# Three token transposes moved into the NSA in-projection, and the ring slots of the sample's sliding-window values exchanged

## Chip, core and metric

The kernel runs on one core of one Trainium2 chip. The metric is the device time of one launch in microseconds (us), the median of several runs.

## What is computed

One inference step of a decoder trunk of four layers, for a prompt of 256 tokens and 8 samples of one token each, all in 32-bit floats. The layers' token mixers are: 0 native sparse attention (NSA), 1 HGRN2, 2 Mamba-2 SSD, 3 NSA again; each is followed by a squared-ReLU MLP. What the change touches is in NSA, that is in layers 0 and 3:

```python
def _nsa_compress(kv_pad, cmp_pos, w1, w2):       # 16-token chunks of the cached keys (r=0) and values (r=1)
    chunks = kv_pad[:, :, :2].reshape(b, n_chunks, CMP_STRIDE, 2, NSA_KV_HEADS, NSA_HEAD_DIM)
    ...
    pa = jnp.einsum('bnlrkd,rlde->bnrke', chunks, w1[:, :CMP_STRIDE])
    pb = jnp.einsum('bnlrkd,rlde->bnrke', chunks, w1[:, CMP_STRIDE:])
    hidden = jax.nn.gelu(pa[:, :-1] + pb[:, 1:] + pos_bias[:, None, :])
    out = jnp.einsum('bnrke,ref->bnrkf', hidden, w2)

# a sample's query attends to: compressed blocks, selected blocks of the 1024 cached tokens, 512 window rows
past = kv_pages[page_table].reshape(b, past_len, 4, NSA_KV_HEADS, NSA_HEAD_DIM)
kv_w_all = jnp.concatenate([win_buf, kv_win.astype(win_buf.dtype)], axis=1)
o = (gates[:, :, 0, ..., None] * o_cmp + gates[:, :, 1, ..., None] * o_sel
     + gates[:, :, 2, ..., None] * o_win)
return o.reshape(b, t, NSA_Q_W).astype(dtype) @ w_out
```

## The kernel before

Each engine has its own program, written out by hand in order; semaphores ("signals") join them, and a barrier of all engines stands at the end of each stage. Weights are streamed in units of 128 x 8 x 512 floats (2 MB) through `ring`, four slots in SBUF; unit u goes to slot u mod 4, and `issue` (line L352) sends it from the SP queue once `w_used` says that the slot's last unit is done with. The other large buffer is `arena`, which each stage cuts up anew.

An NSA layer has five stages, of which four matter here.

**In-projection** (`nsa_in_parts`). PE makes 17 products of the normed tokens with five weight units; ACT moves them to SBUF (`in_taken`). In layer 0 this stage runs inside the first stage of the program and also holds eight units of layer 0's modulation weights (`products`, numbers 4 to 9, then 10 and 11): PE multiplies a unit (L371), DVE copies the product to `ada_tmp` (`move`, L1158), PE turns that (`turn`, L1058), DVE adds a bias (`add`, L380). Layer 0 also flips the position-bias matrices in `bias_skew`, which lies in the arena at columns 20912 to 25008; ACT's queue stores them to DRAM (L1127, 2 MB, counted by `bias_kept`). In both layers the POOL queue meanwhile gathers the cached pages of the first two samples (group 0) into the arena, 64 DMAs of 64 KB (L948, `quarter_pages`, counted by `fetched_pool[0]`). At the stage's end PE turns keys (L1117) and DVE copies them (L1192 to L1199).

**Compression** (`stage_nsa_compress`). Five groups g (four pairs of samples, then the prompt), for each keys (r=0) and values (r=1), makes ten steps n; each has four parts j, numbered m = 4n + j. DVE transposes a part's tokens from G[g%2] into `x[:, j]` (`turn(m)`, L1461 or, for the prompt, L1464; `turned`), for j = 1 to 3 it also writes differences into a ring slot (L1472; `differed`), and PE multiplies them by the weights (L1387 to L1402; `product_made`). G[0] lies in the arena, G[1] in ring slots 0 and 1. Group 1 is gathered from the start of this stage, half by SP and half by POOL, 32 DMAs each; groups 2 and 3 follow once `turned` says that the buffer is free. Between groups 1 and 2 SP also loads two bias tables (L1315, L1316). PE starts with a one-column product (L1342) and ten multiplications by ones to keep its clock up (`keep_clock`, L407); before step 1 it makes 16 one-column products (L1345).

**Prompt attention** (`stage_nsa_prompt`) ends with loads of the sample stage's key chunks 0 to 3 into the four ring slots.

**Sample attention** (`stage_nsa_sample`). Six chunks of keys, x = 0 to 5, in ring "slots" x mod 4 of the stage's own numbering: before the change slot i is ring slot (used + 2 + i) mod 4. PE transposes each chunk (L1845; `pt_ready` counts 8 per chunk) and scores it (L1856). SP's program here is one list: values of page 0, key chunk 4 (after `pt_ready` 8) and 5 (after 16), values of pages 1 to 3, the 16 loads of the sliding window's values into slots 0 and 1 (L1811, after 40 and 48), and the two units of the output projection (L352, after 32), which go to slots 2 and 3. PE multiplies the window's values last (L1882), and the next stage begins with the output projection (L2116).

```python
for q in range(2):
    sp.wait_ge(pt_ready.sem, pt_ready.at(40 + 8 * q))
    ...
sp.wait_ge(pt_ready.sem, pt_ready.at(32))
issue(sp, st["used"] + 2)
```

Of the kernel before, what the change touches and what calls it, by code (L numbers as in the profile page):

```python
# [37 lines left out]
KV = 4  # L38
# [19 lines left out]
SLOTS = 4  # L58
# [103 lines left out]
def hybrid_trunk(nc, a, outs, consts, stop=None):  # L162
# [3 lines left out]
    with ctx:  # L166
# [841 lines left out]

        gates_made = signal("gates_made")

        def nsa_in_parts(l, h):
            L = l // 3
            first = l == 0
            p = nsa_places()
            P = p["rest"]
            G = compress_buffers(P)
            wg = P(8, 48)
            n0 = st["used"]
            at = [FIRST.index(("in", u)) for u in range(5)] if first else list(range(5))
# [132 lines left out]
            def dve_part(v):  # L1152
                step = stepper(v, dve_step)

                def move(q):

                    v.wait_ge(w_used.sem, n0 + FIRST.index(("ada", q)) + 1)
                    ada_moved.on(nc.vector.tensor_copy(ada_tmp[:, :], PS[:, 5, 0:128]))  # L1158

                def add(q):  # L1160

                    v.wait_ge(ada_turned.sem, ada_turned.at(q + 1))
                    ada_added.on(ada_bias(0, 6, 0, 4 * q, 16))

                step(nc.vector.memset(p["qpad"].rearrange("p b a c -> p (b a c)"), 0.0))
                nc.vector.memset(p["kc_s"][:, :, :, 63:64], 0.0)
                v.wait_ge(loaded2.sem, loaded2.at(256))
                for j in range(16):
                    weight_position(v, mT_flat[:, 0:2048].rearrange("p (j e) -> p j e", j=16), L, 0, j, cmp_weighted.at(j))
                v.wait_ge(in_taken.sem, in_taken.at(8))  # L1170
                for par2 in range(2):
                    for at2 in range(2):
                        for h2 in range(2):
                            rows = slice(64 * h2, 64 * h2 + 64)
                            dst = p["qpad"][rows, par2::2, at2, par2 * 16 + 8 * at2 + 4 * h2:par2 * 16 + 8 * at2 + 4 * h2 + 4]
                            src = p["qT"][rows, at2, :, SEQ + par2:T:2].rearrange("p g b -> p b g")
                            nc.vector.tensor_copy(dst, src)
                for n in range(8, 17):
                    if n - 1 in products:
                        add(products[n - 1])  # L1180
                    for f in flips.get(n, ()):
                        bias_matrix(v, f)
                    if n in products:
                        move(products[n])
                if first:
                    move(10)
                    add(10)
                    move(11)
                for j in range(4):
                    v.wait_ge(pt_ready.sem, pt_ready.at(j + 1))  # L1190
                    if j < 2:
                        nc.vector.tensor_copy(p["kT_sel"][:, j, :], PS[:, j, 0:T])  # L1192
                    else:
                        for x in range(2):
                            nc.vector.tensor_copy(p["kT_win"][64 - 64 * x:128 - 64 * x, j % 2, :],
                                                  PS[64 * x:64 * x + 64, j, 0:T])
                    nc.vector.tensor_copy(p["kc_s"][:, j % 2, :, 64 + j // 2], PS[:, j, SEQ:T])
                nc.vector.tensor_copy(p["vnew"][:, 0:256], kv[0:NB, 2, 768:1024])
                nc.vector.tensor_copy(p["vnew"][:, 256:512], kv[0:NB, 2, 1280:1536])  # L1199
                if first:  # L1200
                    add(11)
# [32 lines left out]
        def stage_nsa_compress(l):  # L1234
# [16 lines left out]
            last = 4 * len(order)  # L1251
            by_pairs = (1, 2, 3)

            def loaded_group(v, g):

                v.wait_ge(fetched[g % 2].sem, fetched[g % 2].at((0, 512, 512, 1024, 512 + 64)[g]))
                if g < 4:
                    v.wait_ge(fetched_pool[g % 2].sem, fetched_pool[g % 2].at((0, 512, 512, 1024)[g]))
# [25 lines left out]
                    ins = nc.scalar.activation(p["vc_p"][0:N_CMP_P, :], PS[0:N_CMP_P, 3, 0:256], ACT.Copy)  # L1284
                out_taken.on(ins)

            def rows_of(buffer, r, j):


                return buffer.rearrange("p (y t) (r k h d) -> p t r h k y d", t=2, r=2, k=KV, h=2)[:, j // 2, r, j % 2]  # L1290

            def columns_of(j):


                return x[:, j, :].rearrange("p (o b y) -> p y o b", o=4, b=2)

            def shifted(j):


# [7 lines left out]
            with nc.Block() as block:  # L1307
                @block.sync
                def _(sp):
                    loaded2.on(sp.dma_start(w2, a["nsa_cmp_w2"][L].rearrange("r e f -> e r f")), 16)  # L1310
                    quarter_pages(sp, mybir.EngineType.SP, fetched, L, 1, G, 0)

                    sp.wait_ge(stored.sem, stored.at(0))
                    near, bcmp = prompt_bias(p)
                    bias_near.on(sp.dma_start(near, bias_mats[:, :, 0:GRP, :]), 16)  # L1315
                    bias_near.on(sp.dma_start(bcmp, bias_cmp), 16)  # L1316
                    for g in (2, 3):

                        sp.wait_ge(turned.sem, turned.at(8 * (g - 1)))
                        quarter_pages(sp, mybir.EngineType.SP, fetched, L, g, G, 0)  # L1320
                    sp.wait_ge(bias_near.sem, bias_near.at(32))
                    sp.wait_ge(turned.sem, turned.at(24))
                    src = kv_p[L, 0].rearrange("(c i t) r k d -> i c t (r k d)", i=4, t=2)
                    for i in range(4):
                        fetched[0].on(sp.dma_start(G[0][32 * i:32 * i + 32, 0:2, :], src[i, :, :, 0:512]), 16)
                    for b in range(NB):
                        stored2.on(sp.dma_start(win_s[L, b, 0:WIN - 1], a["cache_nsa_win"][L, b, 1:WIN]), 16)

                @block.gpsimd
                def _(gp):  # L1330
                    for g in (1, 2, 3):
                        if g > 1:
                            gp.wait_ge(turned.sem, turned.at(8 * (g - 1)))
                        quarter_pages(gp, mybir.EngineType.Pool, fetched_pool, L, g, G, 1)

                @block.tensor
                def _(pe):
# [81 lines left out]
                    for n in range(len(order)):  # L1419
                        if n == 1:  # L1420
                            pe.wait_ge(loaded.sem, loaded.at(256))
                            position(1)
                        for j in range(4):

                            if n < cached:
                                if j in by_pairs:
                                    pe.wait_ge(differed.sem, differed.at(3 * n + by_pairs.index(j) + 1))
                                else:
                                    pe.wait_ge(turned.sem, turned.at(4 * n + j + 1))
                                product_made.on(cached_product(n, j))  # L1430
                            else:
                                pe.wait_ge(turned.sem, turned.at(4 * n + j + 1))
                                product_made.on(prompt_product(n, j))
                            if j == 1 and n:
                                out(n - 1)
# [3 lines left out]
                def _(v):  # L1439
# [11 lines left out]
                    def turn(m):  # L1451
# [6 lines left out]
                        if m >= 4:  # L1458
                            v.wait_ge(product_made.sem, product_made.at(m - 3))
                        if n < cached:  # L1460
                            ins = nc.vector.transpose(columns_of(j), rows_of(G[g % 2], r, j))  # L1461
                        else:
                            dst = x[:, j, 0:128].rearrange("p (u y q) -> p y q u", u=2, q=16)
                            ins = nc.vector.transpose(dst, rows_of(G[g % 2], r, j)[:, :, 0, :])  # L1464
# [2 lines left out]
                    def differences(m):  # L1467


                        j = m % 4  # L1470
                        v.wait_ge(turned.sem, turned.at(m + 1))
                        differed.on(nc.vector.tensor_tensor(delta[:, j, :].rearrange("p (a n) -> p a n", a=2), shifted(j),  # L1472
                                                            bc(x[:, j, 512:1024], 1, 2), ALU.subtract))

# [7 lines left out]
                    v.wait_ge(loaded2.sem, loaded2.at(0))  # L1482
                    turn(0)
                    sum_weights(0)
                    turn(1)
                    position(0)
                    for m in range(1, last):
                        n, j = divmod(m, 4)
                        if m + 1 < last:
                            turn(m + 1)  # L1490
                        if n < cached and j in by_pairs:
                            differences(m)
# [40 lines left out]
        def sample_places(l):  # L1533
# [16 lines left out]
            d["new"] = m[:, 1350:1606].rearrange("p (a n) -> p a n", a=2)  # L1550
            d["pn"] = m[0:NB, 1606:1862]
            d["imp"] = m[:, 1862:1926]
            d["slots"] = [ring[:, (st["used"] + 2 + i) % SLOTS, :, :].rearrange("p k n -> p (k n)") for i in range(SLOTS)]
            d["K"] = [x.rearrange("p (c j n) -> p c j n", c=4, j=4) for x in d["slots"]]
            d["vw"] = [x.rearrange("p (j c b n) -> p j c b n", j=2, c=4, b=2) for x in d["slots"][0:2]]
            return d

        k_chunks = [(0, 2), (1, 2), (0, 0), (1, 0), (0, 1), (1, 1)]
# [214 lines left out]
        def stage_nsa_sample(l):  # L1773
# [19 lines left out]
            with nc.Block() as block:  # L1793
                @block.sync
                def _(sp):
# [7 lines left out]
                        key_pages(sp, l, x)  # L1803
                    values(1, 4)
                    for q in range(2):
                        sp.wait_ge(pt_ready.sem, pt_ready.at(40 + 8 * q))
                        for c in range(4):
                            for s in range(2):
                                src = a["cache_nsa_win"][L, 2 * c + s, 256 * q:256 * q + 256, 1]\
                                    .rearrange("(i p) k d -> p i (k d)", p=128)  # L1810
                                fetched_w.on(sp.dma_start(vw[q][:, :, c, s, :], src), 16)  # L1811

                    sp.wait_ge(pt_ready.sem, pt_ready.at(32))
                    issue(sp, st["used"] + 2)

                @block.tensor
                def _(pe):
# [1664 lines left out]
```

## Time and profile before

| what | value |
|---|---|
| median of 3 runs | 2507.48 us (2502.42 to 2513.97) |
| the profiled execution, its own time | 2507.33 us |
| its span in the trace | 2505.7 us |
| mean granted TensorE clock | 0.939 of full speed |
| busy: PE, PEld, DVE, ACT, POOL | 2372.7, 2002.1, 1292.7, 647.6, 188.6 us |
| the four stages named above, layer 0, from the trace | in-projection to 169.97 us, compression from there to about 294, sample attention 380.19 to 453.33 |

Busy time is the union of an engine's instructions. Times in a row of the trace count from the span's start; PE is the matmul side of TensorE, PEld its weight loads, SPq and ACTq the DMA queues of SyncE and ScalarE. What stands in square brackets at a row's end is how long the engine had been idle before it, and what it waited for.

### The profile page before, as it was taken

How to read it: one execution, taken by the hardware profiler on the slowest of the kernel's cores; microseconds unless marked ns; L12 is line 12 of the kernel's file. 1: busy time of each engine (PE TensorE's matmuls, PEld its weight loads, DVE VectorE, ACT ScalarE, POOL GpSimd, SP SyncE). 2: the span in 40 equal slices, each digit the busy share in tenths (PEclk: the TensorE clock that was granted, in tenths of full speed). 3: DMA queues.
4: the chain of work that ended last, by engine and by line, in shares of the span. 5: the costliest groups of instructions: out<-in, count | busy, mean ns of one | idle time of the engine just before them, and what ended most of it. 6: DMA issues, size and time to landing. Idle time of an engine off the chain costs nothing. (4 is left out here: it accounts for less than half of the span.)

```text
span 2505.7 us, 45103 instructions
## 1 busy us (share of the span) xinstructions
PE 2372.7 (95%) x18686; PEld 2002.1 (80%) x18686; DVE 1292.7 (52%) x2074; ACT 647.6 (26%) x1603; POOL 188.6 (8%) x346
## 2 busy tenths in 40 slices
PE   8999998899999888999999999999999998989998
PEld 6568765699987767999888856799996787648998
DVE  2237674366552383665443277076551686526565
ACT  1101372211022342210232195122011115522200
POOL 0245000000000010000000011000005520000000
PEclk8999898999999978999999857999999898999999
DMA  9886727956644318566534244666563675393440
GB/s 347 273 251 166 227 81 244 354 209 225 243 154 153 101 50 295 202 241 231 179 133 138 71 118 146 238 255 227 212 214 110 179 223 163 96 308 135 169 168 18
DMA packets 295776, 472.72 MB, mean 189 GB/s; under 512 B 22428, under 2 KB 120749, under 8 KB 295094
## 3 DMA queue, kind: packets, MB, share of 16 engines
q1 hardware_dynamic: 265714, 432.98, 50.7%
q0 software_dynamic: 10240, 20.99, 3.1%
q10 hardware_dynamic: 19618, 15.86, 2.1%
q8 instruction: 148, 2.42, 0.4%
q14 instruction: 56, 0.46, 0.1%
HBM read 448.72 MB, written 38.04 MB: 194 GB/s over the span
## 5 line engine op out<-in xcount | busy, mean ns | idle before, releaser
L632 PE MATMUL PS<-hT,ring 128*128 128x132 f32 x2048 | 249.6, 277 | 6.8 <-DVE hT L757 4.2
L632 PEld LDWEIGHTS PS<-hT,ring 128*128 128x128 f32 x2048 | 238.3, 190 | 12.0 <-issue 11.3
L632 PE MATMUL PS<-mT,arena 128*128 128x132 f32 x1536 | 184.6, 276 | 0.0
L632 PEld LDWEIGHTS PS<-mT,arena 128*128 128x128 f32 x1536 | 178.7, 190 | 0.0
L2688 PE MATMUL PS<-hT,ring 128*128 128x264 f32 x768 | 172.7, 386 | 0.1
L2688 PEld LDWEIGHTS PS<-hT,ring 128*128 128x128 f32 x768 | 145.1, 190 | 24.9 <-issue 0.4
L769 DVE TENSOR_TENSOR arena<-arena,PS 128x264 f32<-128x264 f32 x224 | 89.6, 426 | 131.1 <-PE PS L632 129.9
L948 POOL DMA_DIRECT2D arena<-in_cache_nsa_kv x192 | 97.4, 507 | 493.2 <-issue 438.8
L632 PE MATMUL PS<-arena,ring 128*128 128x132 f32 x1024 | 126.9, 277 | 0.0
L632 PE MATMUL PS<-hT,arena 128*128 128x132 f32 x1024 | 125.7, 276 | 0.0
L632 PE MATMUL PS<-mT,ring 128*128 128x132 f32 x1024 | 125.7, 276 | 0.0
L632 PEld LDWEIGHTS PS<-arena,ring 128*128 128x128 f32 x1024 | 120.1, 190 | 2.4 <-issue 2.4
L716 ACT ACTIVATE arena<-arena 128x528 f32<-128x528 f32 x64 | 41.1, 642 | 312.0 <-DVE arena L769 312.0
L632 PEld LDWEIGHTS PS<-hT,arena 128*128 128x128 f32 x1024 | 120.5, 190 | 0.3
L632 PEld LDWEIGHTS PS<-mT,ring 128*128 128x128 f32 x1024 | 120.2, 190 | 0.0
L441 DVE TENSOR_SCALAR mT<-mT,coef_post 128x256 f32<-128x256 f32 x64 | 20.1, 351 | 156.4 <-ACT mT L395 156.3
L2116 PE MATMUL PS<-hT,ring 128*128 128x264 f32 x384 | 90.8, 392 | 4.9 <-PEq L1793 3.6
L1092 PE MATMUL PS<-ring,hT 128*128 128x512 f32 x192 | 87.4, 612 | 4.9 <-DMA ring<-in_nsa_w_in 4.9
L721 ACT ACTIVATE hT<-PS 128x264 f32<-128x264 f32 x8 | 3.1, 391 | 338.1 <-PE PS L632 338.1
L2116 PEld LDWEIGHTS PS<-hT,ring 128*128 128x128 f32 x384 | 73.9, 193 | 18.2 <-issue 5.4
L2180 PE MATMUL PS<-hT,ring 128*128 128x264 f32 x384 | 85.9, 386 | 0.1
L2180 PEld LDWEIGHTS PS<-hT,ring 128*128 128x128 f32 x384 | 72.8, 190 | 13.0 <-issue 0.6
(502 smaller groups left out, 4346.0 us busy)
## 6 DMA issues: line engine op xcount, KB each, us to landing
arena<-in_w_ada SPq DMA_DIRECT2D x36, 2048.0 KB, 12.1
ring<-in_w_mlp_in SPq DMA_DIRECT2D x32, 2048.0 KB, 8.9
ring<-in_w_mlp_out SPq DMA_DIRECT2D x32, 2048.0 KB, 8.3
ring<-in_w_ada SPq DMA_DIRECT2D x12, 2048.0 KB, 18.3
ring<-in_ssd_w_in SPq DMA_DIRECT2D x12, 2048.0 KB, 8.0
ring<-in_nsa_w_in SPq DMA_DIRECT2D x10, 2048.0 KB, 9.0
ring<-in_cache_nsa_kv SPq DMA_DIRECT2D x128, 128.0 KB, 3.7
ring<-in_hg_w_in SPq DMA_DIRECT2D x8, 2048.0 KB, 7.9
```

The lines of the kernel that those rows point to most:

```text
L441: nc.vector.tensor_scalar_mul(mT[:, t, 0:SEQ], mT[:, t, 0:SEQ], coef_post[:, t, 0:1])
L632: ins = nc.tensor.matmul(PS[:, bank, at:at + HALF], lhs[:, k, p * 128:(p + 1) * 128], rhs[:, k, :], start=opens and k == 0, stop=closes an ...
L716: step(nc.scalar.activation(x, x, ACT.Relu))
L721: mlp_copied.on(nc.scalar.activation(n1, both(0), ACT.Copy))
L769: mlp_sums.on(nc.vector.tensor_tensor(dst, x, y, ALU.add))
L948: done[g % 2].on(engine.dma_start(G[g % 2][32 * i + b:32 * i + 32:2, 2 * q:2 * q + 2, :], part.rearrange("g c t r n -> (g c) t (r n)")), 16)
L1092: ins = nc.tensor.matmul(PS[:, n % 4, :], hT[:, k, m * 128:(m + 1) * 128], w[:, k, :], start=k == 0, stop=k == 7)
L2116: ins = nc.tensor.matmul(PS[:, 4 * h + m, 0:T], w[:, k, m * 128:(m + 1) * 128], src[:, 8 * d + k, :], start=d == 0 and k == 0, stop=d == d ...
L2180: ins = nc.tensor.matmul(PS[:, n % 4, 0:T], w[:, k, m * 128:(m + 1) * 128], hT[:, k, :], start=k == 0, stop=k == 7)
L2688: ins = nc.tensor.matmul(PS[:, n % 4, 0:T], w[:, k, m * 128:(m + 1) * 128], hT[:, k, :], start=k == 0, stop=k == 7)
```

## The change

Two things. First, DVE's transposes of parts j = 1, 2, 3 of step 0 (group 0, keys) leave the compression stage and stand in the in-projection, ahead of the copy of modulation product 10 in layer 0 and ahead of the key copies in layer 3. They wait for all of group 0's gather, and in layer 0 for the stored bias matrices, since x lies where those lay. Part 0 stays, since the gate weights `wg` lie in its place. Second, the sample stage's slots are numbered from ring slot `used`, the window's values go to slots 2 and 3 after `pt_ready` 24 and 32, and the two output weights to slots 0 and 1, one after `pt_ready` 40 and one after 48.

```diff
@@ nsa_in_parts
+            tokens = Place(P.at)(4, 1024)
...
                 if first:
+                    v.wait_ge(bias_kept.sem, bias_kept.at(32))
+                v.wait_ge(fetched_pool[0].sem, fetched_pool[0].at(1024))
+                for j in EARLY:
+                    turned.on(nc.vector.transpose(columns_of(tokens, j), rows_of(G[0], 0, j)))
+                if first:
                     move(10)
                     add(10)
                     move(11)
@@ stage_nsa_compress
+            def turned_to(m):
+                return turned.at(1 if m in (0, *EARLY) else m + 1 - len(EARLY))
...
-                        sp.wait_ge(turned.sem, turned.at(8 * (g - 1)))
+                        sp.wait_ge(turned.sem, turned_to(8 * (g - 1) - 1))
...
                     turn(0)
                     sum_weights(0)
-                    turn(1)
                     position(0)
                     for m in range(1, last):
                         n, j = divmod(m, 4)
-                        if m + 1 < last:
+                        if m + 1 < last and m + 1 not in EARLY:
                             turn(m + 1)
@@ sample_places
-            d["slots"] = [ring[:, (st["used"] + 2 + i) % SLOTS, :, :].rearrange("p k n -> p (k n)") for i in range(SLOTS)]
+            d["slots"] = [ring[:, (st["used"] + i) % SLOTS, :, :].rearrange("p k n -> p (k n)") for i in range(SLOTS)]
-            d["vw"] = [x.rearrange("p (j c b n) -> p j c b n", j=2, c=4, b=2) for x in d["slots"][0:2]]
+            d["vw"] = [x.rearrange("p (j c b n) -> p j c b n", j=2, c=4, b=2) for x in d["slots"][2:4]]
@@ stage_nsa_sample
-                        sp.wait_ge(pt_ready.sem, pt_ready.at(40 + 8 * q))
+                        sp.wait_ge(pt_ready.sem, pt_ready.at(24 + 8 * q))
...
-                    sp.wait_ge(pt_ready.sem, pt_ready.at(32))
-                    issue(sp, st["used"] + 2)
+                    for i in range(2):
+                        sp.wait_ge(pt_ready.sem, pt_ready.at(40 + 8 * i))
+                        issue(sp, st["used"] + 1 + i)
```

VectorE's order at the end of layer 0's in-projection, before the change (L1158 is the copy of a modulation product, L380 its bias, L1192 the first key copy):

```order
L380 TENSOR_TENSOR mod<-PS,par 128x36 [waits ada_turned]
L1158 COPY ada_tmp<-PS 128x128 [waits w_used]
L380 TENSOR_TENSOR mod<-PS,par 128x36 [waits ada_turned]
L1158 COPY ada_tmp<-PS 128x128 [waits w_used]
L1192 COPY arena<-PS 128x264 [waits pt_ready]
```

and of the changed kernel, where those lines are L1171, L380 and L1210:

```order
L380 TENSOR_TENSOR mod<-PS,par 128x36 [waits ada_turned]
L1202 STREAM_TRANSPOSE arena<-arena 128x128x8 [waits fetched_pool0,bias_kept]
L1202 STREAM_TRANSPOSE arena<-arena 128x128x8 x2
L1171 COPY ada_tmp<-PS 128x128 [waits w_used]
L380 TENSOR_TENSOR mod<-PS,par 128x36 [waits ada_turned]
L1171 COPY ada_tmp<-PS 128x128 [waits w_used]
L1210 COPY arena<-PS 128x264 [waits pt_ready]
```

Three transposes now stand between the bias of product 9 and the copy of product 10. VectorE's order at the start of layer 0's compression, before:

```order
L1461 STREAM_TRANSPOSE arena<-arena 128x128x8 [waits fetched_pool0,fetched0,loaded2]
L1449 TENSOR_TENSOR ring<-mT 128x2x384
L1461 STREAM_TRANSPOSE arena<-arena 128x128x8
L1443 COPY arena<-PS 128x1 [waits aux_ready]
L1461 STREAM_TRANSPOSE arena<-arena 128x128x8
L1472 TENSOR_TENSOR ring<-arena 128x1024 [waits turned]
L1461 STREAM_TRANSPOSE arena<-arena 128x128x8
L1472 TENSOR_TENSOR ring<-arena 128x1024 [waits turned]
L1461 STREAM_TRANSPOSE arena<-arena 128x128x8 [waits product_made]
```

and now:

```order
L1474 STREAM_TRANSPOSE arena<-arena 128x128x8 [waits fetched_pool0,fetched0,loaded2]
L1462 TENSOR_TENSOR ring<-mT 128x2x384
L1456 COPY arena<-PS 128x1 [waits aux_ready]
L1486 TENSOR_TENSOR ring<-arena 128x1024 x2
L1474 STREAM_TRANSPOSE arena<-arena 128x128x8 [waits product_made]
```

Three transposes are gone from between the first one and the one of step 1, which waits for PE's first product. SyncE's order at the end of the sample stage, layer 0, before:

```order
L1811 DMA ring<-in_cache_nsa_win 128x2x256 [waits pt_ready]
L1811 DMA ring<-in_cache_nsa_win 128x2x256 x7
L1811 DMA ring<-in_cache_nsa_win 128x2x256 [waits pt_ready]
L1811 DMA ring<-in_cache_nsa_win 128x2x256 x7
L352 DMA ring<-in_nsa_w_out 128x8x512 [waits w_used,pt_ready]
L352 DMA ring<-in_nsa_w_out 128x8x512 [waits w_used]
```

and now:

```order
L1824 DMA ring<-in_cache_nsa_win 128x2x256 [waits pt_ready]
L1824 DMA ring<-in_cache_nsa_win 128x2x256 x7
L1824 DMA ring<-in_cache_nsa_win 128x2x256 [waits pt_ready]
L1824 DMA ring<-in_cache_nsa_win 128x2x256 x7
L352 DMA ring<-in_nsa_w_out 128x8x512 [waits w_used,pt_ready] x2
```

No DMA changes its place in the list; only the counts waited for and the slots differ.

## Rows read from the trace of the kernel before

**Rows 1.** Engine line of the page: busy us, share, instructions.
```profile
PE 2372.7 (95%) x18686; PEld 2002.1 (80%) x18686; DVE 1292.7 (52%) x2074; ACT 647.6 (26%) x1603; POOL 188.6 (8%) x346
```
**Rows 2.** Waits for each other, PE, layer 0's compression, 169.9 to 294 us.
```profile
PE PS L1387 <- DVE ring L1472: 2.5, 1, 2.5
PE PS L1342 <- PEq L3207: 2.4, 1, 2.4
```
**Rows 3.** The same, layer 3's compression, 1957.9 to 2082 us.
```profile
PE PS L1342 <- PEq L3386: 2.6, 1, 2.6
PE PS L1387 <- DVE ring L1472: 2.3, 1, 2.3
```
**Rows 4.** Timeline of layer 0's compression: start, length, engine, line, tiles, count.
```profile
169.97 1.94 DVE L1461 STREAM_TRANSPOSE arena<-arena 128x1024 f32<-128x1024 f32 x1 [0.42 <-PEq L3207]
...
170.44 4.61 PE L407 MATMUL PS<-ones 128*128 128x256 f32 x10
...
190.73 0.16 DVE L1443 COPY arena<-PS 128x1 f32<-128x1 f32 x1 [1.71 <-PE PS L1345]
...
226.79 1.92 DVE L1461 STREAM_TRANSPOSE arena<-arena 128x1024 f32<-128x1024 f32 x1 [4.90 <-DMA arena<-in_cache_nsa_kv]
...
229.69 3.66 DVE L1461 STREAM_TRANSPOSE arena<-arena 128x1024 f32<-128x1024 f32 x2
```
**Rows 5.** Timeline of SyncE's DMA queue in the same stage.
```profile
170.95 26.07 SPq L948 DMA_DIRECT2D ring<-in_cache_nsa_kv  x32
197.08 0.57 SPq L1315 DMA_DIRECT2D arena<-bias_matrices  x1
197.70 0.46 SPq L1316 DMA_DIRECT2D arena<-bias_matrices  x1
198.70 25.75 SPq L948 DMA_DIRECT2D arena<-in_cache_nsa_kv  x32
224.97 25.52 SPq L948 DMA_DIRECT2D ring<-in_cache_nsa_kv  x32
```
**Rows 6.** Timeline, all engines, end of layer 0's in-projection.
```profile
151.36 2.31 POOL L948 DMA_DIRECT2D arena<-in_cache_nsa_kv  x4 [0.40 <-issue]
...
152.42 1.93 PE L371 MATMUL PS<-ring,cT 128*32 128x128 f32 x64
...
154.41 0.29 DVE L1158 COPY ada_tmp<-PS 128x128 f32<-128x128 f32 x1 [3.44 <-PE PS L371]
...
158.75 0.33 PE L1058 MATMUL PS<-wide,ada_tmp 128*128 128x128 f32 x1
...
161.69 3.62 PE L371 MATMUL PS<-ring,cT 128*32 128x128 f32 x64 [2.61 <-DMA ring<-in_w_ada]
```
**Rows 7.** Line L948, issues starting 153.1 to 153.4 us: the in-projection's last.
```profile
L948 POOL DMA_DIRECT2D arena<-in_cache_nsa_kv x1: 504/504/504, 153.2 to 153.2; - x1
...
DMA to landing us min/median/max: 8.4/8.4/8.4
```
**Rows 8.** Line L948, issues starting 1928 to 1929 us (layer 3's last); line L1127.
```profile
DMA to landing us min/median/max: 2.1/2.2/2.3
...
L1127 ACTq DMA_DIRECT2D bias_matrices<-arena x1: 348/348/348, 141.6 to 141.6; - x1
...
DMA to landing us min/median/max: 13.2/13.2/13.2
```
**Rows 9.** Timeline, layer 3's in-projection: POOL's last gather and DVE's next work.
```profile
1919.20 9.56 POOL L948 DMA_DIRECT2D arena<-in_cache_nsa_kv  x16 [0.75 <-issue]
...
1953.93 0.43 DVE L1192 COPY arena<-PS 128x264 f32<-128x264 f32 x1 [49.83 <-PE PS L1117]
```
**Rows 10.** Timeline, layer 0's sample attention, SyncE's queue and PE.
```profile
420.44 2.17 PE L1856 MATMUL PS<-arena 128*32 128x512 f32 x16
...
428.67 9.70 SPq L1811 DMA_DIRECT2D ring<-in_cache_nsa_win  x16
...
444.90 5.34 PE L1882 MATMUL PS<-ring,arena 128*32 128x512 f32 x32 [2.42 <-DMA ring<-in_cache_nsa_win]
```
**Rows 11.** Stretches: length, busy us of each engine, clock, DMA share, GB/s.
```profile
159.00:161.60 2.60, 0.08 (x1) 0.00 (x0) 0.20 (x1) 0.19 (x2) 0.00 (x0) 1.00 1.02 350
...
163.00:165.30 2.30, 2.30 (x45) 1.86 (x38) 0.00 (x0) 0.00 (x0) 0.00 (x0) 0.53 0.54 201
```

More of the change, by code:

```diff
@@ L1009, in hybrid_trunk, with rows_of, columns_of @@
         gates_made = signal("gates_made")
+        def rows_of(buffer, r, j):
+            return buffer.rearrange("p (y t) (r k h d) -> p t r h k y d", t=2, r=2, k=KV, h=2)[:, j // 2, r, j % 2]
+        def columns_of(x, j):
+            return x[:, j, :].rearrange("p (o b y) -> p y o b", o=4, b=2)
+        EARLY = (1, 2, 3)
         def nsa_in_parts(l, h):
@@ L1285, in compressed @@
                 out_taken.on(ins)
[L1287 to L1295, printed above, removed]
             def shifted(j):
@@ L1317, in _ @@
                     for g in (2, 3):
-                        sp.wait_ge(turned.sem, turned.at(8 * (g - 1)))
+                        sp.wait_ge(turned.sem, turned_to(8 * (g - 1) - 1))
                         quarter_pages(sp, mybir.EngineType.SP, fetched, L, g, G, 0)
                     sp.wait_ge(bias_near.sem, bias_near.at(32))
-                    sp.wait_ge(turned.sem, turned.at(24))
+                    sp.wait_ge(turned.sem, turned_to(23))
                     src = kv_p[L, 0].rearrange("(c i t) r k d -> i c t (r k d)", i=4, t=2)
@@ L1332, in _ @@
                         if g > 1:
-                            gp.wait_ge(turned.sem, turned.at(8 * (g - 1)))
+                            gp.wait_ge(turned.sem, turned_to(8 * (g - 1) - 1))
                         quarter_pages(gp, mybir.EngineType.Pool, fetched_pool, L, g, G, 1)
@@ L1428, in _ @@
                                 else:
-                                    pe.wait_ge(turned.sem, turned.at(4 * n + j + 1))
+                                    pe.wait_ge(turned.sem, turned_to(4 * n + j))
                                 product_made.on(cached_product(n, j))
                             else:
-                                pe.wait_ge(turned.sem, turned.at(4 * n + j + 1))
+                                pe.wait_ge(turned.sem, turned_to(4 * n + j))
                                 product_made.on(prompt_product(n, j))
@@ L1460, in turn @@
                         if n < cached:
-                            ins = nc.vector.transpose(columns_of(j), rows_of(G[g % 2], r, j))
+                            ins = nc.vector.transpose(columns_of(x, j), rows_of(G[g % 2], r, j))
                         else:
@@ L1470, in differences @@
                         j = m % 4
-                        v.wait_ge(turned.sem, turned.at(m + 1))
+                        if m not in EARLY:
+                            v.wait_ge(turned.sem, turned_to(m))
                         differed.on(nc.vector.tensor_tensor(delta[:, j, :].rearrange("p (a n) -> p a n", a=2), shifted(j),
```

## The prediction

> **What bounds the kernel now.** I read the page first: PE is busy for 95% of the span [rows 1], so an edit on another engine counts only where PE waits for that engine. The change touches three kinds of place, each in layer 0 and in layer 3, and I took them one by one with the waits, the timeline and the landing times.
>
> *Compression.* The list of PE's waits shows, beside the stage's opening barrier, one wait of any size in either layer: 2.5 us in layer 0 [rows 2], 2.3 us in layer 3 [rows 3]. The timeline says where it is: DVE's transpose of group 2 starts at 226.79 after 4.90 us of idleness that ended with the gather [rows 4], and PE needs the differences made behind it. At the opening, where the change takes three transposes from DVE, PE is busy without a gap: its ten clock-keeping products run from 170.44 to 175.05, while DVE's first transpose is done at 171.91 [rows 4]. So DVE is ahead of PE there, and PE sets the pace until group 2. What sets group 2's arrival is SyncE's queue: 32 issues from 170.95, two bias tables, 32 issues from 198.70 to 224.45, each piece right behind the last [rows 5]. It has no gap in which it could wait for a transpose.
>
> *In-projection, layer 0.* PE goes from the turn of modulation product 10 at 158.75 to product 11 at 161.69, held 2.61 us by that product's weights [rows 6]. DVE copied product 10 at 154.41, 4.3 us before PE needed the copy [rows 6].
>
> *Sample attention.* PE waits 2.42 us for the sliding window's values [rows 10]. SyncE issues them from 428.67 on, 16 in 9.70 us, while PE had transposed its last key chunk before the 16 scores at 420.44 [rows 10].
>
> **The change, part by part.**
>
> *Three transposes out of compression.* One transpose alone is 1.94 us, and two in a row take 3.66 [rows 4], so DVE is relieved of about 3.66 + 1.94 - 0.1 = 5.5 us in each of the two layers. None of it is on the path. PE's first product needs the transpose that stays; the next need differences that DVE can only make earlier than now. The relief also ends quickly: the copy at 190.73 waited 1.71 us for PE's one-column products [rows 4], and from there DVE's times are as before. SyncE's wait for part 7 comes behind the bias tables, and POOL's starts from the same moment as before. Group 2 lands as late as it did, counted from the stage's start. Gain: 0 in both layers. Bounds: nothing below 0 in cost, and at best the whole 5.5 us a layer.
>
> *Three transposes into layer 3's in-projection.* POOL's last gather is issued by 1928.76, and lands 2.1 to 2.3 us after its issue [rows 8, 9]; DVE's next work is at 1953.93 after 49.83 us of idleness [rows 9]. From about 1931 to 1937 the transposes are covered, with 17 us to spare. Cost 0. Without that cover it would be 5.5 us.
>
> *The same in layer 0.* Here the place matters. The three stand ahead of the copy of product 10, and wait for two things. The bias store is issued at 141.6 and takes 13.2 [rows 8], so it is there at 154.8. POOL's last gather is issued at 153.2, and lands 8.4 us later, at 161.6 [rows 7]; the DMA engines are full, their share 1.02 just before [rows 11]. Now step by step: transposes 161.6 to 167.1 (5.5); the copy of product 10 takes 0.29 [rows 6], to 167.3 with a little overlap; PE's turn needs this copy, and product 11 starts some 0.2 after that turn begins, at 167.5 in place of 161.69. That is +5.8 us. Behind it the chain is the same: product 11, turns of keys, DVE's key copies, the barrier. One small term more: product 11 ran at the lower of the two clock levels (1.2 of 2.4 GHz), granted 0.53 after 2.6 us without work [rows 11]: its 64 matmuls took 3.62 us against 1.93 at the full level [rows 6]. PE will now have been idle for some 8.5 us ahead of it, so it is slow from its first matmul, twice 1.93 = 3.86, +0.2. Sum for layer 0: +6.0 us. The near bound is no cost at all: were the landing the 2.2 us of layer 3 [rows 8], the copy would be done by 161.2, and PE waits until 161.69 anyway. The far bound is a landing at the store's 13.2 [rows 8], 4.8 later: +10.8. I take 8.4, because it is this very DMA, and no traffic ahead of it changes.
>
> *Clock behind the gap.* The stage's ten clock-keeping products took 4.61 us [rows 4], 0.46 each, already at the lower level, so a PE that comes in colder cannot be slower there, only slow for longer. The Trainium skill, "TensorE: Matmul & The Clock Gate" (section on what is actually happening), says that idleness puts the clock at half and that sustained activity gives it back at a moment that shifts from run to run. The trace agrees with the two levels (0.53 at 163 us, 1.00 before); how far the moment shifts no row here shows. By the rule at its worst the sum would be that of the low-clock rival below; by the rows it is 6.0, and I stay with the rows.
>
> *Slots and counts of the sample stage.* SyncE's list of DMAs keeps its order. The counts waited for were all reached when SyncE came to them: the last chunk was transposed by 420.44, and the first window load is issued at 428.67 [rows 10]. The 16 issues are back to back, so the queue's own work ahead of them sets their time, not `pt_ready`. Counts 24 and 32 instead of 40 and 48 release nothing, and the output weights, now after 40 and 48, find these passed too. Another slot holds the same bytes. Gain 0, cost 0; bounds: -2.42 us a layer (the whole wait at the window's values [rows 10]), two layers -4.9.
>
> **Sum.** 0 + 0 + 0 + 6.0 + 0 = +6.0 us on the profiled execution's own 2507.33, which is 0.15 below the median of the runs, so 2513.4 us: 0.24% more.
>
> **The rivals.**
>
> *The relief counts (faster).* DVE would be what PE waits for at the opening of compression, and 5.5 us are won in each layer: 2507.5 - 11.0 + 6.0 = 2502.5 with layer 0's cost, 2496.5 without. For it: DVE works without a gap from 169.97. Against it: no wait of PE on DVE at that place in either layer [rows 2, 3].
>
> *The window's values come earlier.* 2507.5 + 6.0 - 4.9 = 2508.6. Against it: the SyncE queue is never held by the counts [rows 10].
>
> *No cost.* The gather lands by 156, or PE's order gives more room than I see: 2507.5. For it: 2.2 us is what the same DMA takes on a quiet queue [rows 8]. Against: it took 8.4 here.
>
> *The clock stays low (slower).* After the 8.5 us gap PE runs the rest of the in-projection and the opening of compression at 1.2 GHz. Work at that level costs as much again; group 2's late arrival gives 2.5 us of slack [rows 2] before it counts. If the low level reached over 9 us of work beyond where it ends now, the price would be 9 - 2.5 = 6.5, and with 6.0 the sum 12.5: 2520. Against it: the same stage opens after a pause today and has its clock back within ten products.
>
> The change does what it says: the transposes do move, and in the sample stage it says little.
>
> **How the numbers follow.** A measurement of this kernel can tell about 0.5%, 12.5 us, from no change. My forecast (+4 to +9 us) has 0.72, no cost 0.10, the relief 0.05, the window's values 0.04, the low clock 0.07, and 0.02 for something faster that I do not see. All cases but the low clock and that rest lie within 0.5%. Part of the relief case without cost, and the rest, make 0.04 faster; 0.07 slower; 0.89 the same. The range takes in no cost and, beside it, that three runs of the same kernel lay from 2502.4 to 2514.0: 2503.5 below; above, the bound of +10.8 is 2518.3, so 2519.
>
> **What would show it.** Right: in layer 0 the three transposes start at about 161.6 and PE's product 11 at about 167.5 behind a wait of some 8 us for the copy of product 10; compression opens near 176, and from there to the arrival of group 2 is as long as before, 56.8 us; in layer 3 the in-projection is as long as it was; PE still waits 2.4 us for the window's values. Wrong: transposes that start before 156, a compression stage shorter by over 2 us in either layer, or a window load issued earlier relative to its stage.

## The result, and the profile after

| | before | changed |
|---|---|---|
| median, 19 runs each | 2506.45 us (2497.66 to 2515.81) | 2513.57 us (2503.85 to 2522.46) |
| ratio, changed to before | | 1.0030, 95% interval 1.0018 to 1.0041 |
| profiled execution, its own time | 2507.33 us | 2507.55 us |

The change costs 7.1 us by the medians, 4.5 to 10.3 by the interval: more than nothing, and less than the 0.5% that a measurement of this kernel tells with ease. The forecast was 2513.4. That the two agree within 0.2 us is luck: the kernel before came out 0.9 us below the 2507.33 that the forecast started from, and the difference 1.1 us above the forecast 6.0.

The two profiled executions end within 0.3 us of each other, so their spans do not show the change. Single executions spread by 18 us, and what a profile has to offer here is the length of stretches. The end of layer 0's in-projection in the changed kernel's timeline, all engines (start, length, engine, line, tiles, count, idle time before and what ended it):

```profile
150.26 1.93 PE L371 MATMUL PS<-ring,cT 128*32 128x128 f32 x64
...
152.12 5.15 PE L1119 MATMUL PS<-arena,hT 128*128 128x48 f32 x48
...
159.30 5.38 DVE L1202 STREAM_TRANSPOSE arena<-arena 128x1024 f32<-128x1024 f32 x3 [10.48 <-DMA arena<-in_cache_nsa_kv]
164.54 0.26 DVE L1171 COPY ada_tmp<-PS 128x128 f32<-128x128 f32 x1
...
164.85 0.48 PE L1071 MATMUL PS<-wide,ada_tmp 128*128 128x128 f32 x1 [7.58 <-DVE ada_tmp L1171]
...
165.26 3.64 PE L371 MATMUL PS<-ring,cT 128*32 128x128 f32 x64
...
168.83 2.41 PE L1130 MATMUL PS<-wide,arena 128*128 128x128 f32 x12
...
173.86 0.56 PE L1355 MATMUL PS<-ones,rstd 128*128 128x1 f32 x2 [2.35 <-PEq L3221]
```

This answers to [rows 6]. VectorE sits idle for 10.48 us until the gather has landed, makes the three transposes in 5.38, and only then copies product 10 (L1171); PE waits 7.58 us for that copy. From the start of PE's product 10 (150.26) to its first product of compression (173.86) it is 23.60 us. The same stretch was 170.02 - 152.42 = 17.60 before [rows 6] and this row:

```profile
170.02 0.56 PE L1342 MATMUL PS<-ones,rstd 128*128 128x1 f32 x2 [2.36 <-PEq L3207]
```

The difference is 6.0 us. In the list of PE's waits over the whole changed kernel (waiter, what it waited for, us in total, times, longest) the largest new entry is the last row here; the wait for product 11's weights (2.61 us before, [rows 6]) is gone:

```profile
PE PS L1890 <- DVEq L2022: 8.3, 2, 4.1
PE PS L1071 <- DVE ada_tmp L1171: 7.6, 1, 7.6
```

What was taken out of compression bought nothing. Its opening and the arrival of group 2 in the changed kernel's VectorE timeline, beside [rows 4]:

```profile
173.81 1.94 DVE L1474 STREAM_TRANSPOSE arena<-arena 128x1024 f32<-128x1024 f32 x1 [0.42 <-PEq L3221]
...
176.52 2.33 DVE L1486 TENSOR_TENSOR ring<-arena 128x1024 f32<-128x1024 f32 x2
182.85 1.96 DVE L1474 STREAM_TRANSPOSE arena<-arena 128x1024 f32<-128x1024 f32 x1 [3.99 <-PE PS L1407]
...
194.59 0.16 DVE L1456 COPY arena<-PS 128x1 f32<-128x1 f32 x1 [1.75 <-PE PS L1358]
...
230.40 1.93 DVE L1474 STREAM_TRANSPOSE arena<-arena 128x1024 f32<-128x1024 f32 x1 [4.42 <-DMA arena<-in_cache_nsa_kv]
```

VectorE now waits 3.99 us for PE at the transpose of step 1, where it waited for nothing. Group 2 comes 230.40 - 173.81 = 56.6 us after the stage's first transpose; it was 56.8.

In layer 3 the three transposes lie in idle time, as the changed kernel's timeline shows beside [rows 9]:

```profile
1931.24 5.59 DVE L1202 STREAM_TRANSPOSE arena<-arena 128x1024 f32<-128x1024 f32 x3 [26.39 <-DMA arena<-in_cache_nsa_kv]
1954.67 0.43 DVE L1210 COPY arena<-PS 128x264 f32<-128x264 f32 x1 [17.84 <-PE PS L1130]
```

and in layer 0's sample stage the picture is that of before (SyncE's queue and PE, beside [rows 10]):

```profile
429.89 9.39 SPq L1824 DMA_DIRECT2D ring<-in_cache_nsa_win  x16
439.40 3.38 SPq L352 DMA_DIRECT2D ring<-in_nsa_w_out  x2
...
445.78 5.34 PE L1896 MATMUL PS<-ring,arena 128*32 128x512 f32 x32 [2.30 <-DMA ring<-in_cache_nsa_win]
```

In layer 3 PE's wait for the window's values was 0.26 us in this profile and 2.45 before. One profile is no evidence for the slots here: over the profiles below, this wait for both layers together was 3.6 to 6.2 us with the old slots (4 kernels, 5.0 on average) and 2.4 to 5.0 with the new (9 kernels, 3.9).

The profiled execution had its 6 us given back at places that no edit touches. It began product 10 at 150.26 and not at 152.42, 2.2 us earlier, and layer 0's prompt attention took 379.37 - 298.08 = 81.3 us against 380.19 - 294.37 = 85.8, with the same instructions, at a granted clock of 0.90 of full speed against 0.82. This is one execution's luck and not a gain; the timed runs average over it.

### The profile page after: what moved, and what is told of

Same layout as the page of the kernel before. It is cut to its first block and busy times, and to the rows that moved or that the text cites. A ratio compares the mean times of both kernels' runs of the same rounds, so it can differ in the third digit from the quotient of the medians.

```text
span 2505.9 us, 45106 instructions
## 1 busy us (share of the span) xinstructions
PE 2364.2 (94%) x18686; PEld 1995.8 (80%) x18686; DVE 1293.0 (52%) x2074; ACT 647.3 (26%) x1603; POOL 188.0 (8%) x346
## 5 line engine op out<-in xcount | busy, mean ns | idle before, releaser
L948 POOL DMA_DIRECT2D arena<-in_cache_nsa_kv x192 | 97.0, 505 | 490.9 <-issue 436.3
```

The lines of the kernel that those rows point to most:

```text
L948: done[g % 2].on(engine.dma_start(G[g % 2][32 * i + b:32 * i + 32:2, 2 * q:2 * q + 2, :], part.rearrange("g c t r n -> (g c) t (r n)")), 16)
```

## Experiments

Stretch means from PE's product 10 to its first product of compression, layer 0; compression, from there to PE's first product of prompt attention. Before: 17.6 us, and 124.4 and 124.5 us (layers 0 and 3); changed: 23.6, 124.2 and 122.3. The ratios come from rounds of their own, each with the kernel before in it, and are worked out over these rounds, so a ratio can differ a little from the quotient of two medians.

### The two parts of the change, each alone

`slots_only` is the kernel before with the second part alone:

```diff
-            d["slots"] = [ring[:, (st["used"] + 2 + i) % SLOTS, ...
+            d["slots"] = [ring[:, (st["used"] + i) % SLOTS, ...
-            d["vw"] = [... for x in d["slots"][0:2]]
+            d["vw"] = [... for x in d["slots"][2:4]]
-                        sp.wait_ge(pt_ready.sem, pt_ready.at(40 + 8 * q))
+                        sp.wait_ge(pt_ready.sem, pt_ready.at(24 + 8 * q))
```

with the output weights after 40 and 48, as in the change.

> The change's second part alone: new slots and counts in the sample stage, transposes where they were. If SyncE's list of DMAs and not pt_ready sets its times, the ratio to before is 1.000 within 0.002, the stretch from PE's product 10 to its first product of compression in layer 0 is 17.6 us as before, and PE still waits 2.3 to 2.5 us for the window's values. Rival (the earlier counts help): that wait goes and the sample stage (73.1 us in layer 0) is over 2 us shorter.

Measured: 2502.46 us, ratio 0.9986 (0.9974 to 0.9998); stretch 170.64 - 153.06 = 17.6 us; PE waits 4.5 us for the window's values in the two layers together, 4.9 before. The sample stage of layer 0 took 77.3 us and that of layer 3 75.0, neither shorter than before (73.1 and 74.9). The single waits were 2.67 and 1.82 us, on both sides of the 2.3 to 2.5 expected. The ratio lies within the expected 0.002, though its interval leaves 1.000 out.

`early_only` is the change with the sample stage's part undone.

> The change's first part alone: three transposes early in both NSA layers. By my theory all of the slowdown is here: the stretch from product 10 to compression in layer 0 is 23.6 us (+6.0), compression 124.3 to 124.5 us in both layers as before, time +6 us, ratio 1.0024. Rival (the slots cost something too): less than +6 here and the rest in the other run.

Measured: 2513.2 us, ratio 1.0027 (1.0013 to 1.0042); stretch 178.03 - 154.27 = 23.8 us; compression 123.9 and 123.0. The whole slowdown is in this part. PE's rows in it:

```profile
154.27 1.93 PE L371 MATMUL PS<-ring,cT 128*32 128x128 f32 x64
...
169.38 3.64 PE L371 MATMUL PS<-ring,cT 128*32 128x128 f32 x64
...
178.03 0.56 PE L1355 MATMUL PS<-ones,rstd 128*128 128x1 f32 x2 [2.35 <-PEq L3220]
```

Since the slots alone had come out a little fast, I ran them again.

> The slots-only kernel once more, since its ratio came out at 0.9986 (0.9974 to 0.9998). My theory (the slots do nothing): 1.000 within 0.0015, on the other side of the first value as likely as on the same. Rival (they are worth 3.5 us): 0.9986 again, and somewhere a stretch that is shorter in every such kernel.

Measured: 2503.27 us, ratio 0.9986 (0.9969 to 1.0002). The value is the rival's, and it lies just inside my own 0.0015 too, so the forecasts did not divide well. Two runs point to some 3.5 us of gain. But the rival's second mark, a stretch that is shorter in every such kernel, is not there: the sample stage, which the slots touch most, was 73.5 and 74.5 us here, and over all the profiles it took 75.4 us on average with the old slots (8 stages) and 74.8 with the new (18 stages), where single stages spread from 71 to 78. The whole change against `early_only`, which differ in nothing but the slots, shows no gain (1.0030 against 1.0027). Whether the slots are worth anything stays open; if so, it is at most about 0.3% by the intervals. What the profiles leave room for is some 1.2 us: by that much the two sample stages, and in them PE's waits for the window's values, were shorter on average, which is less than they spread from kernel to kernel. No count held an issue in any of them (see below), so such a gain would not come from the relaxed counts.

### Layer 3 alone

```diff
-                if first:
-                    v.wait_ge(bias_kept.sem, bias_kept.at(32))
-                v.wait_ge(fetched_pool[0].sem, fetched_pool[0].at(1024))
-                for j in EARLY:
-                    turned.on(nc.vector.transpose(columns_of(tokens, j), rows_of(G[0], 0, j)))
+                if not first:
+                    v.wait_ge(fetched_pool[0].sem, fetched_pool[0].at(1024))
+                    for j in EARLY:
+                        turned.on(nc.vector.transpose(columns_of(tokens, j), rows_of(G[0], 0, j)))
```

and layer 0's compression as before. The slots are those of the change in this kernel, as they are in `behind_copy`, `at_end` and `twice`.

> The three transposes early in layer 3 alone (there VectorE is idle), slots as in the change. My theory: the cover is full and the relief worth nothing, so 0 us: ratio 1.000 within 0.002, layer 0's stretch back to 17.6 us, layer 3's compression 124.5 us. Rival (relief counts): compression in layer 3 shorter by up to 5.5 us.

Measured: 2506.7 us, ratio 1.0008 (0.9994 to 1.0022); stretch 169.08 - 151.23 = 17.9 us; compression 123.3 and 123.7. The difference between this ratio and the whole change's 1.0030, 5.5 us, is layer 0's part. In the profiles layer 3's part is free, and worth nothing: from PE's first product at the line of L1092 to compression, layer 3's in-projection took 56.4 us against 56.5 before, and compression was no shorter than without it (the averages are given below). By time it is less clear. This kernel was 4.2 us slower by the medians than `slots_only`, which differs in nothing but these three transposes, and `shared_l3` below is 3.7 us slower than `shared_slots` in the same way. `early_only`, at 6.8 us with 6.2 in layer 0's stretch, leaves little room for such a cost. The intervals of each pair overlap, no stage shows where the time would go, and no run settles it.

### Where in layer 0's in-projection the three stand

`behind_copy` puts them between products 10 and 11:

```diff
                 if first:
                     move(10)
                     add(10)
+                    early()
                     move(11)
```

where `early()` holds the two waits and the three transposes.

> As the change, but in layer 0 the three transposes stand behind the copy and bias of product 10, ahead of the copy of product 11. My theory (the copy queued behind the transposes is what costs): PE goes from product 10 to 11 as before, held only by its weights; the transposes run from the gather's landing (about 161.5 us) to 167, and delay only the copy of product 11 (165.4 before) and the key copies behind it: +1.7 to +2 us in place of +6, stretch 19.4 us. Rival (the cost is DVE work anywhere there): +5.5 us.

Measured: 2508.28 us, ratio 1.0014 (0.9999 to 1.0029); stretch 172.68 - 154.04 = 18.6 us, +1.0, where I had expected 1.7 to 2. PE is held by the weights of product 11 again, and the transposes run beside it (timeline, PE and VectorE):

```profile
160.38 0.33 PE L1071 MATMUL PS<-wide,ada_tmp 128*128 128x128 f32 x1
163.20 3.55 PE L371 MATMUL PS<-ring,cT 128*32 128x128 f32 x64 [2.50 <-DMA ring<-in_w_ada]
...
163.03 5.59 DVE L1203 STREAM_TRANSPOSE arena<-arena 128x1024 f32<-128x1024 f32 x3 [2.10 <-DMA arena<-in_cache_nsa_kv]
168.48 0.27 DVE L1171 COPY ada_tmp<-PS 128x128 f32<-128x128 f32 x1
```

The same three transposes, after the same landing, cost 1 us in place of 6: what counts is which copy is queued behind them.

`at_end` puts them behind VectorE's last bias, at the stage's end.

> As the change, but in layer 0 the three transposes stand last in the in-projection, behind VectorE's last bias. My theory (three transposes saved in compression are worth nothing, while VectorE's end sets the stage's end): +5.4 us, stretch 23.0 us, compression 124.4 us. Rival (a transpose is worth the same on either side of the barrier, so moving it over the barrier is free): 0 us, with compression 5.4 us shorter.

Measured: 2508.71 us, ratio 1.0022 (1.0007 to 1.0036), which is 5.5 us (3.2 by the medians); stretch 171.96 - 149.52 = 22.4 us, +4.8, in an execution whose weights for product 11 came 1.2 us earlier than before relative to need (wait 1.39 in place of 2.61); compression 123.2 and 122.9 us, far from the rival's 5.4 us less. A transpose moved over the barrier is paid on one side and not given back on the other.

`twice` makes them twice ahead of the copy of product 10 (`step` makes VectorE wait for its own last instruction):

```diff
+                if first:
+                    for j in EARLY:
+                        ins = nc.vector.transpose(columns_of(tokens, j), rows_of(G[0], 0, j))
+                    step(ins)
                 for j in EARLY:
```

> As the change, but in layer 0 the three transposes are made twice, with one wait of VectorE for itself between: 5.5 us more ahead of the copy of product 10 (output unchanged). My theory (everything from the gather's landing to that copy lies on PE's path): the stretch from product 10 to compression grows from 23.6 to 29.1 us and the time by 11.5 us over before, ratio 1.0045. Rival (part of the 6 us is the clock or the landing and not the transposes): less than 5 us more than the change.

Measured: 2520.45 us, ratio 1.0056 (1.0039 to 1.0073), 14 us with an interval of 10 to 18. The stretch was 180.89 - 152.75 = 28.1 us, 4.5 over the change's. From product 10 to 11 it grew by 20.28 - 15.00 = 5.3, the added transposes; 0.7 came back behind that, 0.5 of it since product 11 took 3.15 us and not 3.64:

```profile
161.65 5.39 DVE L1203 STREAM_TRANSPOSE arena<-arena 128x1024 f32<-128x1024 f32 x3 [10.34 <-DMA arena<-in_cache_nsa_kv]
167.07 5.38 DVE L1206 STREAM_TRANSPOSE arena<-arena 128x1024 f32<-128x1024 f32 x3
172.31 0.26 DVE L1171 COPY ada_tmp<-PS 128x128 f32<-128x128 f32 x1
...
172.62 0.47 PE L1071 MATMUL PS<-wide,ada_tmp 128*128 128x128 f32 x1 [12.97 <-DVE ada_tmp L1171]
173.03 3.15 PE L371 MATMUL PS<-ring,cT 128*32 128x128 f32 x64
```

By its words the rival's mark (less than 5 us more) is met by these 4.5 us. But the 5.3 us of added transposes arrived at product 11 whole, and what is missing was won back behind it, at a higher clock. Every microsecond between the landing and that copy is on PE's path.

### What bounds compression

If SyncE's queue sets group 2's arrival, a shorter queue must shorten the stage, where fewer transposes don't. `tables_last` is the kernel before with the two bias tables behind the gathers:

```diff
                     sp.wait_ge(stored.sem, stored.at(0))
-                    near, bcmp = prompt_bias(p)
-                    bias_near.on(sp.dma_start(near, bias_mats[:, :, 0:GRP, :]), 16)
-                    bias_near.on(sp.dma_start(bcmp, bias_cmp), 16)
                     for g in (2, 3):
                         sp.wait_ge(turned.sem, turned.at(8 * (g - 1)))
                         quarter_pages(sp, mybir.EngineType.SP, fetched, L, g, G, 0)
+                    near, bcmp = prompt_bias(p)
+                    bias_near.on(sp.dma_start(near, bias_mats[:, :, 0:GRP, :]), 16)
+                    bias_near.on(sp.dma_start(bcmp, bias_cmp), 16)
```

> The kernel before, with SyncE's two bias-table loads of the compression stage behind the gathers of groups 2 and 3 in place of ahead of them. My theory (SyncE's queue sets when group 2 arrives): group 2 lands 1.6 us earlier, PE's wait there falls from 2.4 us to about 1, and the stage is 1.5 us shorter in each of the two layers: -3 us. Rival (POOL's half or the transposes set the arrival): no change.

Measured: 2505.74 us, ratio 1.0001 (0.9984 to 1.0017). In the profile compression is 122.0 and 121.5 us, and PE's wait for the differences in it 1.7 us in layer 0 and 0.5 in layer 3. Against an average of 123.5 us over seven such stages that no edit touches, that is 1.5 and 2.0 shorter: the expected 3 us are there in the stages, of one profile, and not in the timed runs, whose interval is 8 us wide; inconclusive by time.

`shared` goes further: the tables stay behind the gathers, and SyncE gathers seven of its eight pages, POOL the eighth.

```diff
-                    quarter_pages(sp, mybir.EngineType.SP, fetched, L, 1, G, 0)
+                    quarter_pages(sp, mybir.EngineType.SP, fetched, L, 1, G, 0, range(0, 7))
...
                         quarter_pages(gp, mybir.EngineType.Pool, fetched_pool, L, g, G, 1)
+                        quarter_pages(gp, mybir.EngineType.Pool, fetched_pool, L, g, G, 0, range(7, 8))
```

> tables_last, and one page of SyncE's eight in each gather (4 of 32 DMAs) goes to POOL's queue, behind its own 32. My theory: SyncE's part is 3.2 us shorter for each group, POOL's 2.4 us longer and still in time, group 2 lands 6 us or more earlier, PE's wait there is gone, and with it the stretch at the lower clock behind it: compression 2.5 to 4.5 us shorter a layer, -5 to -9 us in all, ratio about 0.997. Rival (POOL becomes the bound): its 36 DMAs end after SyncE's and the wait stays.

Measured: 2494.4 us, ratio 0.9959 (0.9943 to 0.9974): 10 us faster than before. SyncE's queue, beside [rows 5], and what is left of PE's waits in layer 0's compression, beside [rows 2]:

```profile
172.47 23.30 SPq L949 DMA_DIRECT2D ring<-in_cache_nsa_kv  x28
196.36 22.85 SPq L949 DMA_DIRECT2D arena<-in_cache_nsa_kv  x28
222.24 22.32 SPq L949 DMA_DIRECT2D ring<-in_cache_nsa_kv  x28
244.61 0.58 SPq L1320 DMA_DIRECT2D arena<-bias_matrices  x1
```

```profile
PE PS L1344 <- PEq L3209: 2.4, 1, 2.4
PE PS L1370 <- ACT arena L1526: 0.4, 1, 0.4
PE PS L1374 <- ACT arena L1529: 0.4, 1, 0.4
```

PE no longer waits for a difference at all, and compression is 119.9 and 120.6 us, some 4 shorter in each layer than in the profile before, some 3 shorter than the average. That this is more than the wait has its reason in the rows behind it. PE in the kernel before, at group 2:

```profile
229.83 1.07 PE L1387 MATMUL PS<-ring,hT 128*128 128x256 f32 x2 [2.50 <-DVE ring L1472]
230.69 1.06 PE L1388 MATMUL PS<-ring,hT 128*128 128x256 f32 x2
...
234.21 0.59 PE L1391 MATMUL PS<-arena,mT 128*128 128x256 f32 x2
234.64 0.59 PE L1392 MATMUL PS<-arena,mT 128*128 128x256 f32 x2
```

Until the row at 234.21 PE works in pairs of 1.06 us, one every 0.86 us; from 234.21 on a pair takes 0.59, and one starts every 0.43. At the later pace the 4.4 us from 229.83 to 234.21 would have been an estimated 2.6, so some 1.8 us were lost beside the 2.5 of the wait. In `shared` PE passes group 2 without a gap and without a slow pair.

`shared_slots` adds the change's slots.

> The shared kernel (tables behind, one page in eight to POOL) with the change's new slots. My theory: as shared alone, ratio 0.996, compression 120 us in each layer. Rival: a further 3 us.

Measured: 2493.67 us, ratio 0.9941 (0.9919 to 0.9963), from 6 runs; compression 120.0 and 120.7. Its interval and that of `shared` overlap in most of their width: no further gain is shown.

`shared_l3` adds the slots and layer 3's early transposes, and asks whether their relief counts once the queue doesn't bound.

> The shared kernel with the change's slots, and the three transposes early in layer 3 alone. With the queue no longer the bound there, does the relief count? My theory (PE itself then sets the pace, it waits for no transpose in the shared kernel): layer 3's compression 120 to 120.6 us as in shared, ratio 0.996. Rival (the queue hid the relief): layer 3's compression up to 5.5 us shorter, ratio 0.994.

Measured: 2497.35 us, ratio 0.9970 (0.9956 to 0.9985); compression 119.5 in layer 0 and 120.6 in layer 3, the same 120.6 as in `shared` without the early transposes. It doesn't count: PE is then the bound itself, and VectorE waits 4.06 us for it at the first transpose of step 1:

```profile
1961.53 1.96 DVE L1476 STREAM_TRANSPOSE arena<-arena 128x1024 f32<-128x1024 f32 x1 [4.06 <-PE PS L1409]
```

By time this kernel is even 3.7 us slower than `shared_slots` by the medians, which is the open point named at `layer3_only`.

## Why the prediction was right

**The sum, +6.0 us.** Measured 7.1 by the medians, 6.8 from `early_only` by its ratio, 6.0 and 6.2 us in the stretch of two profiles. What the stretches show of it is in layer 0's in-projection, as forecast; `slots_only` and `layer3_only` leave the stretch as it was (17.6 and 17.9 us).

**Its terms.** Predicted from the start of product 10: landing after 9.2 us (161.6 - 152.42), product 11 after 15.1. Measured 9.0 and 15.0. The copy that PE needs did stand behind three transposes of 5.4 us, and moving it ahead of them (`behind_copy`) gave 5 of 6 us back in the stretch. For product 11 at the lower clock level I had 3.86 us against a measured 3.64, 0.2 too much; PE's turns of keys took 2.41 where they took 2.16, which I had not counted, and the two cancel.

**Relief in compression, 0.** Right by the time, and by the stages of `layer3_only` and `shared_l3`. One of my own marks for being wrong was met, though: layer 3's compression was 122.3 us in the changed kernel's profile, 2.2 shorter than before. It is not the transposes. `slots_only`, without them, had 122.8, and over the profiles with SyncE's queue unchanged the stage was on average 123.4 with the three early (11 stages, 122.3 to 124.2) and 123.5 without (7 stages of before, `slots_only`, `slots_again` and layer 0 of `layer3_only`, 122.5 to 124.5). My mark was narrower than the stage's own spread of some 2 us.

**SyncE's queue as the bound of compression.** Predicted from the rows, shown by `shared` with `tables_last` beside it.

**The slots, 0.** The counts behaved as read: in every profile, with the old slots and the new, PE was done with its last key chunk at least 4 us before the first window load was issued, so no issue was held by a count. The wait of 2.4 us that I expected to stay was 2.30 in layer 0 and 0.26 in layer 3, with a spread as given above. By time the two runs at 0.9986 leave room for a small gain that I can't place, and the part stays unsettled.

**The rivals.** Relief and no cost fell with `early_only`; the gather landed 8.2 us after its issue, and not the 2.2 that no cost needed. The low clock fell too: the keeping products at the opening of compression took 4.61 us in the changed kernel, as before, and no stretch behind was longer.

## What to carry to other kernels

Work moved into an engine's idle time is free only if nothing that another engine soon needs is queued behind its waits: ask what the next instruction on that queue is for, and put the moved work behind the last such one. Before lightening an engine at a stage's opening, look whether anybody waits for it there; here the stage hung on one queue's issue of small DMAs, and handing 4 of 32 to an idler queue, with two table loads moved behind, won what three transposes couldn't. Where executions spread more than the edit is worth, compare lengths of stretches between the same two instructions, not spans, and set marks no narrower than their spread.

## What the runs showed of the hardware

**A gather's landing depends on what else moves.** The same 64 KB DMA landed 2.2 us after its issue in layer 3 and 8.4 in layer 0 [rows 7, 8], and 8.2 in the changed kernel, with a DMA share of 1.05 between issue and landing (1.04 before, and 0.30 in layer 3). The Trainium skill, "DMA: Bandwidth & Descriptors" (Latency and other measured facts), gives up to 2 us of memory latency at high load; here the loaded landing took 6 us longer than the quiet one, three times that. No run here tells in which part of the way the time passed.

**A longer pause doesn't mean a slower restart.** After 7.58 us without work product 11 ran its 3.64 us at a granted clock of 0.50; after 12.97 us, in `twice`, it had 0.60 on average and took 3.15:

```profile
165.26:168.90 3.64, 3.64 (x66) 2.96 (x66) 0.19 (x1) 0.00 (x0) 0.00 (x0) 0.50 0.02 5
```

```profile
173.03:176.20 3.17, 3.17 (x66) 2.80 (x66) 0.20 (x1) 0.00 (x0) 0.00 (x0) 0.60 0.03 5
```

(columns: stretch, length, busy us of PE, PEld, DVE, ACT and POOL, granted clock, DMA share, GB/s; the first is the changed kernel, the second `twice`). That agrees with the Trainium skill, "TensorE: Matmul & The Clock Gate" (What's actually happening), by which the moment of the rise shifts from run to run.

**Time won by the clock is given back at the queue.** In the profile of `behind_copy` PE's 16 one-column products took 3.63 us, where the kernel before took 4.34. PE came early to group 1, whose first transpose began 29.0 us after the stage's first product (28.9 before), and waited there 3.04 us, which the kernel before does not:

```profile
204.68 1.22 PE L1405 MATMUL PS<-ring,hT 128*128 128x256 f32 x2 [3.04 <-DVE ring L1491]
```

The stage was 123.7 us all the same.
